# Second feed-forward output with tokens on the partitions instead of features

## The edit

The output stage is turned round. A block of g (128 features by 128 tokens) is stationary, and w_out streams 512 columns wide: 22 weight units, 11 for each half of the 1024 output features, each unit with two feature blocks of 512 columns. One unit is used for all five token tiles (NC) before the next, with five PSUM banks open; the last two units are run token tile by token tile. The result has tokens on the partitions, so x must too: VectorE turns its 32x32 blocks during the Strassen rounds, they are stored to DRAM, and 20 gathers with 128-byte pieces, issued by ScalarE, bring them into yo. The gate goes through DRAM as well, and gate and final gain are read back broadcast over partitions. Gated residual and gain are VectorE passes over 128x512; the sums of squares are ScalarE's accumulated output, so the transposes and row sums of TensorE are gone. Eight of the Strassen rounds are written out on VectorE and SyncE, where they stood in a hardware loop.

```diff
@@ tiles
-        xg = sb("xg", [P, 2, T], F32, at=at_h + 2 * B)
+        gb = sb("gb", [P, 2, D], F32, at=at_h)
+        nf_b = sb("nf_b", [P, D], F32, at=at_h + 8 * KB)
+        moved = [sb(f"moved{i}", [P, OW], F32, ...) for i in range(2)]
+        xb = sb("xb", [P, KD, T], F32, at=at_g + 14 * B)
+        d_xb = nc.dram_tensor("d_xb", [KD, P, T], F32).ap()
+        d_gate = nc.dram_tensor("d_gate", [2, D], F32).ap()
@@ sync
+            def load_out_rows():
+                for q in range(2 * UPC):                    # UPC = KF // 2 = 11, OW = 512
+                    c, i = divmod(q, UPC)
+                    sp.wait_ge(lo_ready, U_F2O + q - 1)
+                    sp.dma_start(w_raw[:, q % 2, :].rearrange("p (k f) -> p k f", k=2),
+                                 w_out_v[1][:, 2 * i:2 * i + 2, OW * c:OW * c + OW]).then_inc(w_in[q % 2], 16)
+            def store_turned(k):
+                sp.wait_ge(xt_rdy, k + 1)
+                sp.dma_start(d_xb[k], xb[:, k, :]).then_inc(st_rows, 16)
...
             for t in range(NC):
-                sp.wait_ge(*((y_fin, 1), (y_ev, KD + 1), (y_fin, 2), (y_ev, KD + 3), (y_fin, 3))[t])
+                sp.wait_ge(y_lo, t + 1)
+                sp.wait_ge(*second_done(t))
@@ tensor
+            def out_rows(units, c, t):
+                for q in units:
+                    i = q % UPC
+                    for k in range(2):
+                        if q < UPC and t == 0:
+                            pe.wait_ge(g_rdy, KF + 2 * i + k + 1)
+                        gh, gl = (g[:, 2 * i + k, t * P:t * P + P] for g in (g2_hi, g2_lo))
+                        wh, wl = (w[:, q % 2, OW * k:OW * k + OW] for w in (w_hi, w_lo))
+                        for n, (g, w) in enumerate(((gh, wh), (gl, wh), (gh, wl))):
+                            last = pe.matmul(ps[OB[c][t]][:, :], g, w, start=i == 0 and k == 0 and n == 0,
+                                             stop=i == UPC - 1 and k == 1 and n == 2)
+                return last
+            for q in range(2 * UPC - 2):
+                c, i = divmod(q, UPC)
+                pe.wait_ge(lo_ready, U_F2O + q + 1)
+                for t in range(NC):
...
+                    if q == UPC and t >= 3:
+                        pe.wait_ge(*out_read(t - 3))
+                    last = out_rows((q,), c, t)
+                    if i == UPC - 1 and t < NC - 1:
+                        last.then_inc(oc_done, 1)
                 last.then_inc(mm_done, 1)
+            pe.wait_ge(lo_ready, U_F2O + 2 * UPC)
+            for t in range(NC):
+                out_rows((2 * UPC - 2, 2 * UPC - 1), 1, t).then_inc(oc_done, 1)
-            swiglu_out(U_F2O, A_F2O, KF, g2_hi, g2_lo, banks_free(1), lambda j: turned(j - 1) if j > 0 else None, upto=KD - 1)
...
@@ scalar
+            act.wait_ge(pr_done, 7 * SE[1])
+            act.wait_ge(op_rdy, 7 * SE[1])
+            act.wait_ge(st_rows, 16 * (KD + 2))
+            for i in range(2):
+                act.dma_start(gb[:, i, :], d_gate[i:i + 1, :].to_broadcast([P, D])).then_inc(in_rows, 16)
+            act.dma_start(nf_b[:, :], norm_f.rearrange("(a f) -> a f", a=1).to_broadcast([P, D])).then_inc(in_rows, 16)
+            for b in range(T // 32):
+                t, p0 = b // 4, b % 4 * 32
+                act.dma_start(yo[p0:p0 + 32, t, :].rearrange("p (c j) -> p c j", j=32),
+                              view(d_xb[0, 0, 32 * b:], [[T, 32], [32 * T, D // 32], [1, 32]])).then_inc(in_rows, 16)
+            for q in range(3, 2 * UPC):
+                split_rows(q)
+                if 0 <= q - UPC - 2 < NC:
+                    row_sum(0, q - UPC - 2)
+            for t in range(NC):
+                row_sum(1, t)                               # Square, accum_out=rs[:, n:n + 1]
+                row_root(t)                                 # Sqrt of the sum, bias from the first half's sum
+                if t > 0:
+                    first_half(t - 1)                       # yo[:, t, 0:OW] *= rfin
+            first_half(NC - 1)
@@ vector
+            def turn_blocks(k):
+                nc.vector.transpose(xb[:, k, :], x[:, k, :]).then_inc(xt_rdy, 1)
...
+                    for k in range(KD):
+                        s = S0[f] + 1 + k
+                        seven(f, s, s % 2, before_c21=lambda: turn_blocks(k))
...
+            def residual_rows(c, t):
...
+                nc.vector.tensor_tensor(moved[n % 2][:, :], ps[OB[c][t]][:, :], gb[:, min(t, 1), cols], ALU.mult
+                                        ).then_inc(x_upd, 1)
+                nc.vector.tensor_tensor(yo[:, t, cols], yo[:, t, cols], moved[n % 2][:, :], ALU.add).then_inc(x_upd, 1)
+            def second_half(t):
+                nc.vector.reciprocal(rfin[:, t:t + 1], rfin[:, t:t + 1]).then_inc(r_rdy, 1)
+                nc.vector.scalar_tensor_tensor(out=yo[:, t, OW:], in0=yo[:, t, OW:], scalar=rfin[:, t:t + 1],
+                                               in1=nf_b[:, OW:], op0=ALU.mult, op1=ALU.mult).then_inc(r_rdy, 1)
+            for q in range(3, UPC + 1):
+                split_rows(q)
+            dve.wait_ge(in_rows, 16 * (T // 32 + 3))
+            for t in range(NC):
+                residual_rows(0, t)
+            for q in range(UPC + 1, 2 * UPC):
+                split_rows(q)
...
+            for t in range(NC):
+                residual_rows(1, t)
+                if t > 0:
+                    second_half(t - 1)
+            second_half(NC - 1)
```

More of the change, by code:

```diff
@@ L44 @@
 FF = 2816
-CUT = 3
-TCUT = CUT * P
 KF = FF // P
@@ L77 @@
 U_F2O = U_F2I + 2 * NP[1]
-U_END = U_F2O + 3 * KD + 3
+OW = 512
+UPC = KF // 2
+OB = ((4, 5, 6, 7, 0), (1, 2, 3, 4, 5))
 U_IN, U_OUT = (U_F1I, U_F2I), (U_F1O, U_F2O)
@@ L300, in hybrid_layer @@
         yo_lo = sb("yo_lo", [P, 4, T], F32R, at=at_g + 28 * B)
-        xg = sb("xg", [P, 2, T], F32, at=at_h + 2 * B)
-        rfin = sb("rfin", [P, NC], F32, at=at_h + 5 * B)
+        gb = sb("gb", [P, 2, D], F32, at=at_h)
+        nf_b = sb("nf_b", [P, D], F32, at=at_h + 8 * KB)
+        moved = [sb(f"moved{i}", [P, OW], F32, at=at_h + 12 * KB + 4 * OW * i) for i in range(2)]
+        rs, rb, rfin = (sb(n, [P, w], F32, at=at_h + 16 * KB + 64 * i)
+                        for i, (n, w) in enumerate((("rs", 2 * NC), ("rb", NC), ("rfin", NC))))
         yo = sb("yo", [P, NC, D], F32, at=at_h + 8 * B)
@@ L410, in hybrid_layer @@
             "osq_rdy", "oq_rdy", "osum", "ort_rdy", "orr_rdy", "oz_rdy", "ob_mm", "on_rdy", "yh_rdy", "yl_rdy"))
-        xg_rdy, y_tr, y_ev, y_fin, out_done = (sem(n) for n in (
-            "xg_rdy", "y_tr", "y_ev", "y_fin", "out_done"))
+        xt_rdy, st_rows, in_rows = (sem(n) for n in ("xt_rdy", "st_rows", "in_rows"))
+        oc_done, yn_rdy, y_lo, out_done = (sem(n) for n in ("oc_done", "yn_rdy", "y_lo", "out_done"))
+        out_read, out_added = ((lambda n, i=i: (x_upd, 2 * KD + 2 * n + i + 1)) for i in range(2))
+        inverted, second_done = ((lambda t, i=i: (r_rdy, 6 + 2 * t + i + 1)) for i in range(2))
         GROUPS = ((0, 0, TP), (1, TP, T))
@@ L575, in load_pairs @@
                 load_pair(f, S0[f] + 1, 1, pair_cols(NP[f] + 1))
-                with sp.Fori(S0[f] // 2 + 1, SE[f] // 2) as r:
+                r0 = S0[f] // 2 + 1
+                if f == 1:
+                    for k in range(KD):
+                        s = 2 * r0 + k
+                        sp.wait_ge(op_rdy, 7 * s - 8)
+                        load_pair(f, s, k % 2, pair_cols(NP[f] - S0[f] + s))
+                        store_turned(k)
+                    r0 += KD // 2
+                with sp.Fori(r0, SE[f] // 2) as r:
                     for q in range(2):
@@ L580, in load_pairs @@
                 sp.wait_ge(op_rdy, 7 * (SE[f] - 2) + 6)
-                (load_out if f else load_out_columns)(U_OUT[f], w_out_v[f])
+                if f == 0:
+                    load_out_columns(U_OUT[f], w_out_v[f])
+                else:
+                    load_out_rows()
             sp.wait_ge(*hf_rdy(0, KD - 1))
@@ L724, in _ @@
                     load_w(U_F2I + 2 * i + b, b, w_in_v[1][:, :, bass.ds(P * i + b * FF, P)], KD)
+            sp.wait_ge(gain_rdy, 5)
+            for i in range(2):
+                sp.dma_start(view(d_gate[i, 0:], [[1, P], [P, KD]]), gate[:, 2, :, i],
+                             allow_slow_non_contiguous=True).then_inc(st_rows, 16)
             sp.wait_ge(mm_done, U_F2I)
@@ L730, in _ @@
             load_pairs(1)
-            for b, (k0, k1) in enumerate(KO):
-                load_w(U_F2O + 3 * KD + b, b % 2, w_out_v[1][:, k0:k1, P * (KD - 1):P * KD], k1 - k0)
             for t in range(NC):
-                sp.wait_ge(*((y_fin, 1), (y_ev, KD + 1), (y_fin, 2), (y_ev, KD + 3), (y_fin, 3))[t])
+                sp.wait_ge(y_lo, t + 1)
+                sp.wait_ge(*second_done(t))
                 dst = y_prompt[0] if t == 0 else y_sample[0, (t - 1) * P:t * P, :]
@@ L1367, in _ @@
             strassen(1)
[L1369 to L1390, removed]
-                last.then_inc(mm_done, 1)
```

(109 more changed lines are left out.)

## The computation

```python
D_MODEL, D_FF = 1024, 2816

def _rmsnorm(x, g):
    y = x * lax.rsqrt(jnp.mean(x * x, axis=-1, keepdims=True) + EPS)
    return y * g

def _swiglu(h, w_in, w_out):
    a, b = jnp.split(h @ w_in, 2, axis=-1)
    return (jax.nn.silu(a) * b) @ w_out

def _layer(...):
    ...                                   # first feed-forward, mixer
    h = _rmsnorm(x, norm_ffn2) * (1 + sc3) + sh3
    x = x + 0.5 * gt3 * _swiglu(h, w_ffn2_in, w_ffn2_out)
    return x, s_f, s_b

# sh3, sc3, gt3: one row for the 128 prompt tokens, another for the 512 sample tokens
y_prompt = _rmsnorm(xp, norm_final)
y_sample = _rmsnorm(xs, norm_final)
```

## Baseline

| what | value |
| --- | --- |
| median of 3 runs | 1317.3 us (1315.69 to 1318.86) |
| the profiled execution, own time | 1315.66 us |
| its span in the trace | 1313.9 us |
| TensorE busy | 1296.8 us (99%), 9177 matmuls |
| VectorE busy | 922.8 us (70%) |
| ScalarE busy | 561.9 us (43%) |
| granted TensorE clock, mean | 0.998 |
| bytes moved | 153.47 MB, mean 117 GB/s |

### Its profile

How to read it: one execution, slowest core, us unless ns; L and a number is a source line. 1 busy time by engine, 2 the same in 40 slices (tenths; PEclk the granted TensorE clock), 3 DMA queues, 4 the chain that set the end, 5 groups by cost and what they waited for, 6 DMA issues and landing times.

```text
span 1313.9 us, 23932 instructions
## 1 busy us (share of the span) xinstructions
PE 1296.8 (99%) x9177; PEld 1271.7 (97%) x9177; DVE 922.8 (70%) x1531; ACT 561.9 (43%) x928; POOL 89.1 (7%) x71
## 2 busy tenths in 40 slices
PE   8999999999999999999999999999999999999997
PEld 7889999999999999999999899999999999999997
DVE  5668878878888855566699866648877877852223
ACT  6524534336432235553323653445543433642223
POOL 0000000000000000001313662000000000000000
PEclk9999999999999999999999999999999999999999
DMA  9871322323467732213643552231332232222223
GB/s 373 302 258 43 103 76 84 96 78 89 145 203 205 217 93 69 76 49 92 190 135 84 151 146 81 65 97 49 98 96 74 85 96 75 65 76 74 74 73 139
DMA packets 223317, 153.47 MB, mean 117 GB/s; under 512 B 22493, under 2 KB 206086, under 8 KB 222214
## 3 DMA queue, kind: packets, MB, share of 16 engines
q1 hardware_dynamic: 221620, 151.55, 38.0%
q10 hardware_dynamic: 1618, 0.81, 0.2%
HBM read 140.41 MB, written 11.93 MB: 116 GB/s over the span
## 4 chain that ended last, share of the span: by engine, by line
PE 90%; DVE 5%; DMA 2%; ACT 1%; issue 1%; SPq 0%; DVEq 0%; ACTq 0%
PE ps L754 42%; PE ps L941 32%; PE ps L1330 3%; PE ps L1389 1%; PE ps L871 1%; PE ps L1113 1%; PE ps L1316 1%; DMA w_raw<-in_w_ffn_in 1%; DVE sub_tmp L2522 1%; DVE w_lo L2014 1%; PE ps L1100 1%; DMA w_raw<-in_w_mix_in 1%; PE ps L816 1%; PE ps L1209 1%; PE ps L1216 1%
## 5 line engine op out<-in xcount | busy, mean ns | idle before, releaser
L1425 ACT ACTIVATE w_hi<-w_raw 128x1024 fp32r<-128x1024 f32 (+1 forms) x106 | 108.5, 1024 | 335.0 <-PE ps L754 274.3
L2014 DVE TENSOR_TENSOR w_lo<-w_raw,w_hi 128x1024 fp32r<-128x1024 f32 (+1 forms) x106 | 125.4, 1184 | 113.8 <-ACT w_hi L1425 110.6
L754 PE MATMUL ps<-h_hi,w_hi 128*128 128x320 f32 x736 | 172.7, 316 | 0.1
L754 PE MATMUL ps<-h_lo,w_hi 128*128 128x320 f32 x736 | 169.5, 311 | 0.0
L754 PE MATMUL ps<-h_hi,w_lo 128*128 128x320 f32 x736 | 169.2, 311 | 0.0
L754 PE MATMUL ps<-g_hi,w_hi 128*128 128x320 f32 x660 | 151.4, 311 | 0.6 <-DVE w_lo L2014 0.6
L754 PE MATMUL ps<-g_lo,w_hi 128*128 128x320 f32 x660 | 150.3, 309 | 0.0
L754 PE MATMUL ps<-g_hi,w_lo 128*128 128x320 f32 x660 | 150.3, 309 | 0.0
L754 PEld LDWEIGHTS ps<-h_hi,w_hi 128*128 128x128 f32 x736 | 123.4, 189 | 4.1 <-issue 3.9
L941 PE MATMUL ps<-T_hi,S_hi 128*128 128x320 f32 x408 | 126.0, 309 | 0.0
L941 PE MATMUL ps<-T_hi,S_lo 128*128 128x320 f32 x408 | 126.0, 309 | 0.0
(11 more groups left out here) (381 smaller groups left out, 2756.4 us busy)
## 6 DMA issues: line engine op xcount, KB each, us to landing
w_raw<-in_w_ffn_in SPq DMA_DIRECT2D x50, 512.0 KB, 4.1
cw_raw<-in_w_ada SPq DMA_DIRECT2D x40, 512.0 KB, 4.4
w_more<-in_w_ffn_in SPq DMA_DIRECT2D x34, 512.0 KB, 5.0
ada_w<-in_w_ada SPq DMA_DIRECT2D x16, 1024.0 KB, 9.0
w_raw<-in_w_ffn_out SPq DMA_DIRECT2D x34, 448.0 KB, 3.7
w_raw<-in_w_mix_in SPq DMA_DIRECT2D x28, 512.0 KB, 3.8
w_raw<-in_w_ffn_out SPq DMA_DIRECT2D x17, 512.0 KB, 4.0
w_raw<-in_w_mix_out SPq DMA_DIRECT2D x8, 512.0 KB, 3.9
```

The costliest lines, as they stand in the source:

```text
L754: last = pe.matmul(to[a_slot][b], w, m[:, k0 + k, part[b]], start=start and k == 0 and n == 0, stop=stop and k == kt - 1 and n == 2)
L1425: nc.scalar.activation(w_hi[:, slot, 0:kt * P], w_raw[:, slot, 0:kt * P], ACT.Copy).then_inc(hi_ready, 1)
L2014: nc.vector.tensor_tensor(w_lo[:, slot, 0:kt * P], w_raw[:, slot, 0:kt * P], w_hi[:, slot, 0:kt * P].bitcast(F32), ALU.subtract).then_inc( ...
```

## On the chip

Slower: a run takes 0.77% more time than it did.

The changed kernel takes 1328.05 us (median of 4 runs, 1325.9 to 1328.41) against 1317.26 us before (4 runs): a ratio of 1.0077, 95% interval 1.0064 to 1.009. It is slower by 10.8 us; 1307 us had been forecast. The profiled execution took 1328.28 us, its span is 1326.5 us.

The account below looks back on a forecast made before the run. The prediction took the stage as bound by TensorE: 10 us less there and 0.8 us less at the end, against 0.5 us allowed for added VectorE transposes, gave 1307 us from 1317.26, range 1302.5 to 1314.5.

Parts of the forecast that it names:

- TensorE's own time: Output stage: 158.8 us before, 148.5 us after for 660 matmuls of 512 columns, without transposes; 10 us less.
- The end behind the last matmul: Chain after TensorE's last matmul: five steps in a row of about 3.1 us, against 3.85 us before; 0.8 us off.
- Eight transposes on VectorE: Added in the Strassen loop: about 0.8 us each, a 12 us round has over 2 us free; 0.5 us allowed in all.
- The gather: Loading x in 20,480 pieces of 128 bytes: at least 36 us at 28 ns each, wanted only after about 75 us.
- The strongest way to slower: Queue holds ScalarE at gathers ahead of weight splits; TensorE waits some 17 us, about 1325 us; slower in all 0.12.

## Afterwards

### Why the prediction was wrong

The changed kernel is 10.8 us slower because ScalarE issued 20 gathers of x, 1024 pieces of 128 bytes each, ahead of the split of the fourth weight block of the output stage, and its program stood at them for 22.6 us. TensorE had weights for three blocks, 20.4 us of work, and waited 14.8 us for the fourth. That block's data lay there long before: its load was issued at 1153.97 us and took 3.6 us to land; only its split was missing. After the wait it ran at a lower clock for a while. With only the gathers moved (three after each later weight split) the first wait was gone and the kernel took 1312.45 us in place of 1328.05. A second wait, of 2.5 us, was not forecast; with it taken away too, the kernel took 1305.75 us, 10.8 us under the kernel before, timed beside it at 1316.58.

Point by point:

- TensorE's own time, the sum of 158.8 us before and 148.5 after: right. Measured by the chain, the stage took 159.7 us before (from 1145.92 to 1305.64 us), and its 660 matmuls take 149.9 us when nothing holds them up. The same columns in fewer, wider matmuls, with the transposes gone, are worth 9.8 us (10 forecast). The forecast's totals were both about 1 us low, and two of its counts were misread: the trace before has 15 transposes in the 50 us from 1200, not 12, and 10 row sums, not 5. The difference hardly feels it. The first and the last piece of the stage in the chain before:

```profile
1145.92 38.71 PE ps L754 x264
...
1300.49 5.15 PE ps L1389 x42
```

- The end behind the last matmul, 0.8 us shorter: right, 0.6 measured.
- Eight transposes on VectorE, put at 0.8 us each and 0.5 us in all for TensorE: the size was right, 0.84 each, and TensorE paid nothing. The Strassen rounds took 222.2 us from the first product to the first output matmul in both traces. The instructions in the trace after:

```profile
L2187 DVE STREAM_TRANSPOSE xb<-x x8: 836/840/842, 949.8 to 1035.9; 128x640 f32<-128x640 f32 x8
```

- The gather, "wanted only after about 75 us", and so free: this is the step that failed. The sum went by when the data are needed, and put at nothing, without a reason, what stands behind the transfers in the program of the engine that issues them, though the prediction's own way to slower named it. The gathered rows did come in time. What came late was the weight split that ScalarE had next in its program.
- The strongest way to slower, ScalarE held up by its queue, with a wait of some 17 us and 1325 us: this is what happened, and it had been given a chance of 0.12 for all ways to slower. The wait was 14.8 us. That 1325 came so near 1328 is partly luck: the wait was put too long by 2, while the second wait and the lower clock, 5.75 us together, were not in it. The premise was also too dear: at least 36 us for all pieces, from 28 ns for each 512-byte piece; the gathers were issued in 22.6 us. And the wait is not the issue time less the 20 us of work in store, as the forecast had it: the issues began 8.9 us after the first output matmul, and 3.8 us of table load and split came behind them. That makes 35.28 us to the fourth block, against 20.44 us of work, so 14.84. A stay of more than about 7.7 us was enough. In rows of 4096 bytes the gathers held ScalarE for 11.7 us, and TensorE waited 4.0.
- Not in the sum: the last two weight units are wanted together, and the last one's split waits for the place that the unit before the pair holds. That cost 2.45 us. With a third place for that one split, the last 570 matmuls ran as one piece, and the kernel took 1321.82 us with the gathers left as they were.
- Not in the sum: the clock after a wait. TensorE's granted clock was 0.50 in the 2.3 us after the first gap and from 1304 to 1306 us, after the second, that is the lower of its two levels, 1.2 GHz. The 510 matmuls behind the first gap took 1.7 us more than at the undisturbed spacing (0.2271 us each, in the kernel without either wait), the 60 behind the second 1.6 us more. The length of the gap made little difference: behind the gap of 4.0 us, with gathers in long rows, the same 510 took 117.52 us, again 1.7 more.

The account from the first output matmul to the span's end, 168.0 us before and 178.0 after: 9.8 less in matmuls and 0.6 less in the end, 14.8 and 2.45 more in waits, 1.7 and 1.6 more by the clock. That makes 178.1. The two profiled spans differ by 2.6 us more than this, and those lie ahead of the Strassen rounds, in parts that the change doesn't touch; other kernels with the same code there began the output stage at 1145.8 to 1147.9 us, so this is scatter between executions.

The profile before held the sign that matters: ScalarE was busy only 13.22 of 50 us in the stage, and yet each weight block passes through it. A lightly loaded engine can still be the one that the bottleneck waits for.

### What to carry to other kernels

In these traces the issue of a transfer took its turn in the program of the engine that issued it. When one engine both issues many transfers and makes something that the bottleneck needs, count how long the issues hold it up, and compare that with the work the bottleneck has in store, less what is used up before the issues begin and what the next step itself takes (here 20.4 us, less 8.9 and 3.8). Spread the issues between the engine's own steps. And when a last piece of work is regrouped so that it needs two buffers at once, ask when the second buffer comes free. A gap in TensorE's work, of 2.45 to 14.8 us here, cost its length and 1.6 to 1.9 us more at the lower clock.

### What the runs showed of the hardware

- Gathers of 128 KB in 1024 pieces of 128 bytes held ScalarE's program 0.71 us each (median), with single stays up to 4.83 us; the first of them were issued behind three broadcast loads of 512 KB. In rows of 4096 bytes a gather held it 0.45 us, though it landed up to 11.2 us after its issue; a 512 KB broadcast load issued just before held it 0.35 to 0.49 us. The Trainium skill, Perfetto Trace Analysis, section "DMA Instruction — HWDGE (DVE, Sync)", says that the issuing sequencer is free for its next instruction only after all descriptors of the transfer are generated. The trace agrees from 1159.8 to 1180.0 us, where 18 gathers were issued and ScalarE computed nothing. Beside the first two gathers it still ran activations that stood ahead of them in its program.
- Small pieces went faster than the kernel before let one think: from 1170 to 1180 us, a share of 1.15 of 16 DMA engines at 179 GB/s is 13.2 ns for each piece of 128 bytes, where a 512-byte piece had been put at 28 ns in the same way from the weight loads.
- Pieces of 128 bytes did not starve the weight loads once spread: with 0.74 of the DMA engines' time taken, TensorE was busy 10.00 of 10 us. Crowded together they stood beside one 512 KB weight load, the fifth block's, that took 9.1 us, against 3.7 as the median; it still landed before ScalarE came to it.
